# RWKV stage: value part, product with the inverse and 32x32 merges over two PSUM banks, U read in two halves

## The chip, the cores and the metric

The kernel runs on the 8 cores of one Trainium2 chip. All operands are fp32. The metric is device time in microseconds (us) of the slowest core, over one launch. Each core computes on its own; no data passes between cores.

## The reference

One inference step of a decoder trunk with two layers. Layer 0 projects the normalised input once into RWKV-7 columns, GLA columns and a gate; RWKV-7 time mixing (8 heads of 64) and GLA run side by side, and a joint output projection follows. Layer 1 is a gated causal convolution. The prompt has 2048 tokens, and each of 8 sample rows has 4.

Only the RWKV recurrence matters here. For each head, with a 64x64 state `S`:

```
def _rwkv_step(S, inp):
    r, w, k, v, kk, a = inp
    sa = einsum('bhvk,bhk->bhv', S, -kk)
    S = S * w[:, :, None, :] + sa[..., None] * (kk * a)[:, :, None, :] + v[..., None] * k[:, :, None, :]
    return S, einsum('bhvk,bhk->bhv', S, r)
```

## The kernel before, in words

The prompt is cut into 8 blocks of 256 tokens, and the sample is a ninth. The recurrence within a chunk of 64 tokens is solved in closed form, so that it becomes products of 64x64 matrices and one triangular inverse for each head and chunk. A block has 4 chunks, the sample 1: 33 chunks in all. The 8 heads lie as 4 tiles `u` of two heads `h` each.

The stage (`rwkv_step`) is a software pipeline over blocks. In step s, block e = s is projected (`project`, line 781: 9 jobs of 8 matmuls each) and made into keys and gains; for block i = s-1 the products of keys are formed (`products`, line 852) and its 32x32 diagonal blocks are inverted on POOL (lines 1397, 1400), with DMAs before and after; block c = s-2 is carried through the recurrence chunk by chunk (index q). The order on each engine is the order in which `tensor`, `scalar`, `vector` and `gpsimd` write it out. There is no planner: semaphores alone tie the engines together, and a wait on an engine holds back everything behind it there. DVE and ACT have lists (`pend`) of work for block e, taken up between the pieces of the recurrence.

For one chunk of block c the order on TensorE is: the value part (`value_part`, line 829) and the state part (line 963), which add up to R in the first 128 columns of two PSUM banks, PR and PU; the product of values into the change of the state (line 976); 8 matmuls of `project`; the product with the inverse (line 993), whose result U goes to columns 256 to 511; 8 more of `project`; the product of U into the change of the state (line 1013); the value part of the next chunk. On DVE: R is copied out (line 1341), pending work, U is copied out (line 1347, `v_U`), pending work, the new state in two operations (lines 1355 and 1360), pending work.

Before the chunks of a block, its inverse is completed from 32x32 blocks: `merge_left` (line 895), a copy of the result on ACT (line 1140), `merge` (line 904), a copy on DVE (line 1319).

A matmul with 64 rows of input and 64 columns of output uses a quarter of the array. Its row half is set by the partitions on which its inputs lie, its column half by those on which its output lies. In `value_part` and in line 993 both halves are `halves[u % 2]`, so two of the four quarters are used. The lists of matmuls are in the order TILES4, in which the two values of `u` alternate for one `h`, then for the other. A 64x64 fp32 matmul stands in the trace as two records; a 32x32 one too.

`turn_keys` (line 858) turns the keys of block i through the same two banks PU and PR at the start of a step, and waits at line 861 for a count of copies of R or U. Its results are copied on ACT (line 1123).

Of the kernel before, what the change touches and what calls it, by code (L numbers as in the profile page):

```python
# [27 lines left out]
ACT = mybir.ActivationFunctionType  # L28
# [9 lines left out]
BLK, C = 256, 64  # L38
# [9 lines left out]
RU, GU = 4, 2  # L48
# [16 lines left out]
INV = 32  # L65
# [22 lines left out]
def build(nc, A):  # L88
    ctx = ExitStack()
    with ctx:  # L90
# [85 lines left out]
        halves = [(0, 64), (64, 128)]  # L176
# [424 lines left out]
        def rwkv_step(step, B, Z, n0):  # L601
# [85 lines left out]
                                 p_inv=2 * (INV - 1), p_id=1)  # L687
            if c is not None:
                made_here.update(s_R=nch, s_U=nch, s_LV=nch, s_YS=len(outs), s_Y=len(outs), s_SU=nch, s_T1=1, s_X21=1, a_Y=2 * len(outs), a_T1=2,
                                 v_R=nch, v_U=nch, v_S=nch, v_Sn=nch, v_X21=2)  # L690

            def fill_of(x):
                return fill[x:x + 1]
# [29 lines left out]
            def packed(t):  # L723

                return t.rearrange("p (g h t) -> p h g t", h=2, t=C)

            TILES4 = [(u, h) for g in range(RU // 2) for u, h in ((2 * g, 0), (2 * g + 1, 0), (2 * g, 1), (2 * g + 1, 1))]

            def sync(sp):
# [36 lines left out]
            def tensor(pe):  # L766
# [56 lines left out]

                def value_part(q):

                    for u, h in TILES4:
                        lo, hi = halves[u % 2]
                        a = at(u, h)
                        mm = nc.tensor.matmul(PRS[lo:hi, h, col(u):col(u) + C], L2[lo:hi, q, a:a + C], VT[lo:hi, q, a:a + C],
                                              start=u < 2, stop=False, skip_group_check=True)  # L830
                    mm.then_inc(s_LV, 1)
# [24 lines left out]
                def turn_keys(q):  # L856

                    if q >= 2:
                        pe.wait_ge(a_bt, n0.a_bt + q - 1)
                    else:  # L860
                        pe.wait_ge((v_R, v_U)[q], (n0.v_R, n0.v_U)[q])
                        pe.wait_ge(a_Y, n0.a_Y)
                    dst = (PU, PR)[q % 2]
                    for x, src in enumerate((Bi, Ki)):
                        for g in range(RU // 2):
                            mm = nc.tensor.matmul(dst[:, x * 256 + g * P:x * 256 + (g + 1) * P], src[:, q, 2 * g:2 * g + 2, :].rearrange("p u t -> p (u t)"), ident,
                                                  start=True, stop=True, is_transpose=True, skip_group_check=True)
                    mm.then_inc(s_tr, 1)
# [15 lines left out]
                def merge_left():  # L884

                    pe.wait_ge(v_XA, n0.v_XA)
                    if i is not None:
                        pe.wait_ge(a_bt, n0.a_bt + ni)
                    else:
                        pe.wait_ge(v_U, n0.v_U)  # L890
                        pe.wait_ge(a_Y, n0.a_Y)
                    for x in range(4 * nch):
                        for up in range(2):
                            lo = up * C
                            mm = nc.tensor.matmul(PR[lo + INV:lo + C, x * INV:(x + 1) * INV], LT[lo:lo + INV, x, INV:C], XA[lo:lo + INV, x, :],
                                                  start=True, stop=True, skip_group_check=True)
                    mm.then_inc(s_T1, 1)

                def merge():
                    pe.wait_ge(a_T1, n0.a_T1 + 2)  # L900
                    for x in range(4 * nch):
                        for up in range(2):
                            lo = up * C
                            mm = nc.tensor.matmul(PR[lo:lo + INV, x * INV:(x + 1) * INV], T1[lo + INV:lo + C, x, :], XT[lo + INV:lo + C, x, INV:C],
                                                  start=True, stop=True, skip_group_check=True)
                    mm.then_inc(s_X21, 1)

# [39 lines left out]
                for q in range(nch if c is not None else 0):  # L947
# [42 lines left out]
                    for u, h in TILES4:  # L990
                        lo, hi = halves[u % 2]
                        a = at(u, h)
                        mm = nc.tensor.matmul(PR[lo:hi, 256 + a:256 + a + C], XT[lo:hi, q * 4 + (u // 2) * 2 + h, :], B["R"][q % 2][lo:hi, a:a + C],
                                              start=True, stop=True, skip_group_check=True)
                    mm.then_inc(s_U, 1)
                    if e is not None:
                        project(2 + 2 * q, MOST if q == NCH - 1 else range(KT))
                    for j in fill_of(2 * q + 1):
                        gla_project(j)
                    pe.wait_ge(v_U, n0.v_U + q + 1)  # L1000
                    if q in outs:

                        oc = out_place(c, q)
# [41 lines left out]
            def scalar(act):  # L1045
# [90 lines left out]
                if c is not None:  # L1136
                    act.wait_ge(s_T1, n0.s_T1 + 1)
                    for up in range(2):
                        lo = up * C + INV
                        nc.scalar.activation(T1[lo:lo + INV, 0:4 * nch, :], PR[lo:lo + INV, 0:4 * nch * INV].rearrange("p (x t) -> p x t", t=INV), ACT.Copy).then_inc(a_T1, 1)  # L1140
                if i is not None and ni > 1:
                    keep_values(1)
                pend = []
# [39 lines left out]
            def vector(dve):  # L1183
# [131 lines left out]
                if c is not None:  # L1315
                    dve.wait_ge(s_X21, n0.s_X21 + 1)
                    for up in range(2):
                        lo = up * C
                        nc.vector.tensor_copy(XT[lo:lo + INV, 0:4 * nch, INV:C], PR[lo:lo + INV, 0:4 * nch * INV].rearrange("p (x t) -> p x t", t=INV)).then_inc(v_X21, 1)
                pend = []  # L1320
                if e is not None:
                    mix(0)
# [16 lines left out]
                for q in range(nch if c is not None else 0):  # L1339
                    dve.wait_ge(s_R, n0.s_R + q + 1)  # L1340
                    nc.vector.tensor_copy(packed(B["R"][q % 2][:]), heads(PRS, 2)).then_inc(v_R, 1)
                    run_pending()
                    if step > SAMPLE:
                        for j in fill_of(2 * q):
                            gla_gate(j)
                    dve.wait_ge(s_U, n0.s_U + q + 1)
                    nc.vector.tensor_copy(B["U"][q % 2][:], PR[:, 256:512]).then_inc(v_U, 1)
                    run_pending()
                    if step > SAMPLE:
                        for j in fill_of(2 * q + 1):  # L1350
                            gla_gate(j)
                    dve.wait_ge(s_SU, n0.s_SU + q + 1)
                    if q:
                        dve.wait_ge(v_S, n0.v_S + q)
                    nc.vector.tensor_tensor(B["Sn"].rearrange("p (g y) v -> p y g v", y=2), heads(SSS, 2), S.rearrange("p (g y) v -> p y g v", y=2), ALU.add).then_inc(v_Sn, 1)
                    if q in outs:

                        dve.wait_ge(s_Y, n0.s_Y + q - outs[0] + 1)
                    dve.wait_ge(v_Sn, n0.v_Sn + q + 1)
                    nc.vector.tensor_tensor(S[:], B["Sn"][:], ebC[:, :, q:q + 1].to_broadcast([P, RU, C]), ALU.mult).then_inc(v_S, 1)  # L1360
                    run_pending()
# [786 lines left out]
```

## Time and profile before

| | us |
|---|---|
| median of 3 runs | 1066.06 |
| lowest, highest run | 1061.86, 1069.87 |
| span of the profiled execution (core 0, the slowest) | 1062.7 |
| spans of the 8 cores | 1045.1 to 1062.7 |
| TensorE busy (MATMUL) | 932.0 (88%) |
| VectorE busy | 490.2 (46%) |
| ScalarE busy | 341.5 (32%) |
| GpSimd busy | 260.4 (25%) |

The span runs from the first to the last instruction of the profiled execution; it is the only time that the page gives for it. Busy time of TensorE counts a record from its start to its modelled end, so that overlapping records count once. The RWKV stage takes up about 225 to 788 us of the span. "mean" of a group is the duration of one record, and overlapping records make the group's busy time less than count by mean.

### The profile page before, as it was taken

To read this page: it belongs to the slowest core of one execution; us is meant where nothing else is said; L and a number is where in the kernel's file an instruction comes from. 1 tells how busy PE (TensorE), PEld (TensorE's weight loads), DVE (VectorE), ACT (ScalarE), POOL (GpSimd) and SP (SyncE) were. 2 spreads that over 40 slices of the span, in tenths; PEclk is the share of its full clock that TensorE was granted. 3 is DMA by queue.
4 is the path that set the end of the run, shared out by engine and by line. 5 is a ranking of instruction groups with operands and counts; after the bars stand their busy time and mean duration, and the time that the engine had idled before them with its cause. 6 is when DMAs were issued, how large, how long until landed. Compare 5 with 4: busy or idle time off the path is not lost. (4 is left out here: it accounts for less than half of the span.)

```text
span 1062.7 us, 20388 instructions; the slowest of 8 cores (1045.1 to 1062.7 us)
## 1 busy us (share of the span) xinstructions
PE 932.0 (88%) x8566; PEld 704.1 (66%) x8566; DVE 490.2 (46%) x1060; ACT 341.5 (32%) x718; POOL 260.4 (25%) x596
## 2 busy tenths in 40 slices
PE   4998999989399999999897987988976898997886
PEld 2654557877287777777676766666755676775775
DVE  1222351354537365555628266222136103999642
ACT  3333322436125352524333352131123213220231
POOL 0000001007354362708272451804300000000003
PEclk9999999999699999999999999998967699998987
DMA  8599100011121213030201332141128284000001
GB/s 259 171 324 299 25 35 18 24 25 46 26 66 22 72 18 74 8 77 10 33 20 21 91 100 72 61 118 33 22 85 279 68 286 159 2 2 7 0 1 41
DMA packets 88928, 82.32 MB, mean 77 GB/s; under 512 B 64610, under 2 KB 81028, under 8 KB 87172
## 3 DMA queue, kind: packets, MB, share of 16 engines
q1 hardware_dynamic: 86388, 72.09, 24.1%
q10 hardware_dynamic: 2448, 8.91, 2.6%
q8 instruction: 68, 1.11, 0.4%
q14 instruction: 24, 0.20, 0.1%
HBM read 74.41 MB, written 6.58 MB: 76 GB/s over the span
## 5 line engine op out<-in xcount | busy, mean ns | idle before, releaser
L1397 POOL TENSOR_TENSOR It<-IL,X 128x126 f32<-128x126 f32 (+22 forms) x279 | 111.3, 399 | 260.4 <-DMA IL<-tmp_LX 239.2
L781 PE MATMUL bank<-block_lora_state,projection_weights 128*128 128x257 f32 x576 | 136.0, 386 | 3.8 <-DVE vx L1195 2.2
L1400 POOL TENSOR_TENSOR X<-X,It 128x126 f32<-128x126 f32 (+22 forms) x279 | 122.7, 440 | 21.9
L781 PEld LDWEIGHTS bank<-block_lora_state,projection_weights 128*128 128x128 f32 x576 | 106.0, 189 | 22.8 <-issue 4.5
L781 PE MATMUL bank<-odd_block,projection_weights 128*128 128x257 f32 x432 | 101.6, 385 | 4.1 <-DVE odd_block L1297 2.3
L781 PEld LDWEIGHTS bank<-odd_block,projection_weights 128*128 128x128 f32 x432 | 79.6, 189 | 18.5 <-DVE vx L1195 4.8
L1915 DVE SCALAR_TENSOR_TENSOR work<-work,ccw 128x256 f32<-128x256 f32 x192 | 76.8, 481 | 0.0
L1064 ACT ACTIVATE tmp<-bank,rpar 128x256 f32<-128x256 f32 x64 | 29.6, 470 | 144.0 <-PE bank L781 144.0
L820 PE MATMUL bank<-Hm,projection_weights 128*128 128x293 f32 (+1 forms) x272 | 73.9, 425 | 1.8 <-ACT work L1089 1.0
L296 PE MATMUL bank<-Wkg,xT 128*128 128x272 f32 x224 | 61.3, 431 | 10.0 <-DMA xT<-in_xp 9.3
L820 PEld LDWEIGHTS bank<-Hm,projection_weights 128*128 128x128 f32 (+1 forms) x272 | 49.9, 188 | 19.3 <-issue 5.1
L296 PEld LDWEIGHTS bank<-Wkg,xT 128*128 128x128 f32 x224 | 45.1, 207 | 23.3 <-DMA xT<-in_xp 9.3
L1749 PE MATMUL bank<-Hm,Wc 128*128 128x293 f32 (+1 forms) x240 | 58.5, 400 | 0.0
L1195 DVE SCALAR_TENSOR_TENSOR work<-bank,omm,tmp 128x256 f32<-128x256 f32 x32 | 15.4, 482 | 82.8 <-ACT tmp L1064 82.8
L1749 PEld LDWEIGHTS bank<-Hm,Wc 128*128 128x128 f32 x240 | 45.4, 189 | 11.5
L321 PE MATMUL bank<-xk,kd 128*128 128x512 f32 x112 | 51.8, 605 | 0.6 <-DVE kd L477 0.6
L1749 PE MATMUL bank<-Hm,projection_weights 128*128 128x293 f32 (+1 forms) x144 | 38.9, 433 | 10.0 <-DVE work L1898 7.6
L1997 POOL TENSOR_SCALAR block_lora_state<-rstd_r_residual,cvec 128x261 f32<-128x261 f32 x8 | 7.5, 942 | 161.5 <-DVE rstd_r_residual L1986 161.5
L1377 POOL MEMSET XT<- 128x1024 f32 x2 | 1.8, 953 | 179.1 <-POOLq L105 179.1
L852 PE MATMUL bank<-Zc,aa 64*64 64x64 f32 x512 | 16.1, 248 | 30.9 <-DVE Zc L1275 12.4
L1749 PEld LDWEIGHTS bank<-Hm,projection_weights 128*128 128x128 f32 x144 | 29.6, 208 | 18.8 <-DVE work L1898 8.0
L1663 PE MATMUL bank<-mixed,WO 128*128 128x293 f32 x128 | 34.4, 423 | 3.2 <-PEq L105 3.2
(318 smaller groups left out, 1557.8 us busy)
## 6 DMA issues: line engine op xcount, KB each, us to landing
projection_weights<-in_w_gla ACTq DMA_DIRECT2D x17, 512.0 KB
Wc<-in_w_odd SPq DMA_DIRECT2D x5, 1536.0 KB, 19.9
xk<-in_xt SPq DMA_DIRECT2D x6, 1024.0 KB, 10.0
xT<-in_xp SPq DMA_DIRECT2D x6, 1024.0 KB, 12.9
projection_weights<-in_w_rk SPq DMA_DIRECT2D x1, 4608.0 KB, 25.6
IL<-tmp_LX SPq DMA_DIRECT2D x18, 256.0 KB, 4.4
projection_weights<-in_w_odd SPq DMA_DIRECT2D x1, 4608.0 KB, 31.5
block_lora_state<-in_xp SPq DMA_DIRECT2D x4, 1028.0 KB, 8.4
```

The costliest lines, as they stand in the source:

```text
L296: mm = nc.tensor.matmul(psA[i % 2][:, 0:KGW], xT[g % 2][:, k, o:o + P], Wkg[:, k, :], start=(k == 0), stop=(k == KT - 1))
L321: mm = nc.tensor.matmul(psG[u][x][:, :], kd[i % 2][:, u * P:(u + 1) * P], xk[g % 3][:, h, x * 512:(x + 1) * 512], start=(i == 0), stop=(i ...
L781: mm = nc.tensor.matmul(pj(j)[:, 0:nproj], W[:, j, k * P:(k + 1) * P], rhs[:, k, :], start=(k == 0), stop=(k == KT - 1))
L820: mm = nc.tensor.matmul(PJ[j % 2][0:m, 0:MC], Wb[:, j % JO, x * P:x * P + m], Hm[:, x, :], start=(x == 0), stop=(x == KT - 1))
L852: mm = nc.tensor.matmul(PA[x % 2][h][lo:hi, o:o + C], src[hl:hh, q, u, :], Rt[hl:hh, u, r0:r0 + C] if own else Zi[hl:hh, q, u, :], start=T ...
L1064: nc.scalar.activation(dst[:, 0:n], src[:, 0:n], ACT.Copy, scale=m).then_inc(a_tmp, 1)
L1195: nc.vector.scalar_tensor_tensor(dst, now, om, before, ALU.mult, ALU.add).then_inc(v_mix, 1)
L1397: nc.gpsimd.tensor_tensor(It[:, 0:mc, 0:w], IL[:, j:j + 1, j + 1:INV].to_broadcast([P, mc, w]), X2[:, 0:mc, j:j + 1].to_broadcast([P, mc, ...
L1400: nc.gpsimd.tensor_tensor(X2[:, 0:mc, j + 1:INV], X2[:, 0:mc, j + 1:INV], It[:, 0:mc, 0:w], ALU.add).then_inc(p_inv, 1)
L1663: mm = nc.tensor.matmul(bank[t % 4][:, 0:MC], WO[:, x, t * P:(t + 1) * P], O[:, x, :], start=(x == 0), stop=(x == KT - 1))
L1749: mm = nc.tensor.matmul(dst[:, 0:MC - lo], w, H2[:, x, lo:MC], start=(x == 0), stop=(x == KT - 1))
L1915: nc.vector.scalar_tensor_tensor(a[:], src, cw[:, t, d:d + 1], a[:], ALU.mult, ALU.add).then_inc(Z["v_tap"], 1)
```

## The change

In the value part the matmuls are issued in another order, CROSSED: neighbours now differ in `u % 2` and in `h`, and thus in the bank, since `h` picks the bank there. The product with the inverse writes the half with `u % 2 = 0` to PR and the other to PU, where both went to PR. In the two merges, the results of the upper 64 partitions go to PU and those of the lower 64 stay in PR. The copies of the merges, two in number as before, read the bank that goes with their half. The copy of U becomes two copies of 64 partitions by 256 elements, one for each bank, and each counts on `v_U`; the waits on `v_U` are scaled to it, and `turn_keys` waits for U where it waited for R.

```diff
-                                 v_R=nch, v_U=nch, v_S=nch, v_Sn=nch, v_X21=2)
+                                 v_R=nch, v_U=2 * nch, v_S=nch, v_Sn=nch, v_X21=2)
...
+            CROSSED = [(u, (u + y) % 2) for y in range(2) for u in range(RU)]
...
                 def value_part(q):
-                    for u, h in TILES4:
+                    for u, h in CROSSED:
...
                     else:
-                        pe.wait_ge((v_R, v_U)[q], (n0.v_R, n0.v_U)[q])
+                        pe.wait_ge(v_U, n0.v_U)
                         pe.wait_ge(a_Y, n0.a_Y)
...
-                            mm = nc.tensor.matmul(PR[lo + INV:lo + C, x * INV:(x + 1) * INV], LT[lo:lo + INV, x, INV:C], XA[lo:lo + INV, x, :],
+                            mm = nc.tensor.matmul((PR, PU)[up][lo + INV:lo + C, x * INV:(x + 1) * INV], LT[lo:lo + INV, x, INV:C], XA[lo:lo + INV, x, :],
...
-                            mm = nc.tensor.matmul(PR[lo:lo + INV, x * INV:(x + 1) * INV], T1[lo + INV:lo + C, x, :], XT[lo + INV:lo + C, x, INV:C],
+                            mm = nc.tensor.matmul((PR, PU)[up][lo:lo + INV, x * INV:(x + 1) * INV], T1[lo + INV:lo + C, x, :], XT[lo + INV:lo + C, x, INV:C],
...
-                        mm = nc.tensor.matmul(PR[lo:hi, 256 + a:256 + a + C], XT[lo:hi, q * 4 + (u // 2) * 2 + h, :], B["R"][q % 2][lo:hi, a:a + C],
+                        mm = nc.tensor.matmul((PR, PU)[u % 2][lo:hi, 256 + a:256 + a + C], XT[lo:hi, q * 4 + (u // 2) * 2 + h, :], B["R"][q % 2][lo:hi, a:a + C],
...
-                    pe.wait_ge(v_U, n0.v_U + q + 1)
+                    pe.wait_ge(v_U, n0.v_U + 2 * q + 2)
...
-                        nc.scalar.activation(T1[lo:lo + INV, 0:4 * nch, :], PR[lo:lo + INV, 0:4 * nch * INV]...
+                        nc.scalar.activation(T1[lo:lo + INV, 0:4 * nch, :], (PR, PU)[up][lo:lo + INV, 0:4 * nch * INV]...
...
-                        nc.vector.tensor_copy(XT[lo:lo + INV, 0:4 * nch, INV:C], PR[lo:lo + INV, 0:4 * nch * INV]...
+                        nc.vector.tensor_copy(XT[lo:lo + INV, 0:4 * nch, INV:C], (PR, PU)[up][lo:lo + INV, 0:4 * nch * INV]...
...
-                    nc.vector.tensor_copy(B["U"][q % 2][:], PR[:, 256:512]).then_inc(v_U, 1)
+                    for x, (lo, hi) in enumerate(halves):
+                        nc.vector.tensor_copy(B["U"][q % 2][lo:hi, :], (PR, PU)[x][lo:hi, 256:512]).then_inc(v_U, 1)
```

## Rows read from the trace of the kernel before

**Rows 1.** Span and mean granted TensorE clock of the slowest core.

```profile
core 0: 1062.7 us, clock 0.940
```

**Rows 2.** A stretch: length, PE, PEld, DVE, ACT, POOL busy, clock, DMA share, GB/s.

```profile
404.00:463.00 59.00, 54.43 (x764) 42.99 (x764) 33.89 (x65) 23.60 (x40) 27.31 (x63) 1.00 0.20 42
```

**Rows 3.** TensorE's waits, 225 to 800 us: total us, times, longest.

```profile
PE bank L852 <- DVE L L1309: 12.3, 5, 7.8
PE bank L852 <- DVE rstd_r_residual L1370: 6.6, 3, 3.2
...
PE bank L963 <- DVE Sp L1360: 5.1, 10, 1.0
```

**Rows 4.** Groups of TensorE by shape, whole span: count, busy us, mean ns, idle before.

```profile
L829 PE MATMUL bank<-VT,L 64*64 64x64 f32 x528 | 23.1, 229 | 4.8 <-DVE XT L1319 3.1 <-ACT rstd_r_residual L1177 1.7
L993 PE MATMUL bank<-Rs,XT 64*64 64x64 f32 x528 | 22.9, 227 | 4.7 <-DVE Rs L1341 4.5
...
L1013 PE MATMUL bank<-Us,BKT 64*64 64x64 f32 x528 | 15.9, 232 | 0.0
...
L904 PE MATMUL bank<-XT,T1s 32*32 32x32 f32 x528 | 10.6, 193 | 2.0 <-ACT T1s L1140 1.3 <-issue 0.6
L895 PE MATMUL bank<-XA,LT 32*32 32x32 f32 x528 | 10.1, 191 | 7.5 <-ACT BKT L1123 6.4 <-DVE XA L1288 1.1
```

**Rows 5.** Timeline of line 993, windows ending at 489.64, 489.69, 489.985: start, us, count.

```profile
489.53 0.33 PE L993 MATMUL bank<-Rs,XT 64*64 64x64 f32 x3
489.53 0.33 PE L993 MATMUL bank<-Rs,XT 64*64 64x64 f32 x4
489.53 0.62 PE L993 MATMUL bank<-Rs,XT 64*64 64x64 f32 x14
```

**Rows 6.** Timeline of line 1013, windows ending at 483.06 and 483.125.

```profile
482.90 0.34 PE L1013 MATMUL bank<-Us,BKT 64*64 64x64 f32 x8
482.90 0.40 PE L1013 MATMUL bank<-Us,BKT 64*64 64x64 f32 x12
```

**Rows 7.** Timeline of line 798, window ending at 495.205, then whole.

```profile
494.67 0.70 PE L798 MATMUL bank<-xl,block_lora_state 64*128 64x256 f32 x4
494.67 1.14 PE L798 MATMUL bank<-xl,block_lora_state 64*128 64x256 f32 x8
```

**Rows 8.** Timeline of line 904, window ending at 470.085, then whole.

```profile
470.00 0.25 PE L904 MATMUL bank<-XT,T1s 32*32 32x32 f32 x4
470.00 1.20 PE L904 MATMUL bank<-XT,T1s 32*32 32x32 f32 x64
```

**Rows 9.** Two lines of DVE: ns min/median/max, first and last start, shapes.

```profile
L1347 DVE COPY Us<-bank x33: 407/415/425, 305.8 to 783.4; 128x256 f32<-128x256 f32 x33
L1319 DVE COPY XT<-bank x18: 279/679/689, 296.2 to 779.5; 32x512 f32<-32x512 f32 x16, 32x128 f32<-32x128 f32 x2
```

**Rows 10.** Timeline of DVE, 456.3 to 463.4 and one row of 455 to 512.

```profile
457.12 0.41 DVE L1347 COPY Us<-bank 128x256 f32<-128x256 f32 x1
457.46 1.21 DVE L1267 SCALAR_TENSOR_TENSOR aa<-aa,work 128x1024 f32<-128x1024 f32 x1
...
462.37 0.41 DVE L1308 COPY LT<-bank 128x256 f32<-128x256 f32 x1
462.70 0.41 DVE L1309 TENSOR_TENSOR L<-bank,K 128x256 f32<-128x256 f32 x1
...
494.43 0.48 DVE L1195 SCALAR_TENSOR_TENSOR work<-bank,omm,tmp 128x256 f32<-128x256 f32 x1 [2.52 <-ACT tmp L1064]
```

**Rows 11.** Timeline of TensorE, 455 to 512: the waits and neighbours that the sum uses.

```profile
485.23 0.46 PE L963 MATMUL bank<-Sp,Zc 64*64 64x64 f32 x16 [0.33 <-DVE Sp L1360]
...
490.14 3.75 PE L781 MATMUL bank<-odd_block,projection_weights 128*128 128x257 f32 x16
493.81 0.46 PE L1013 MATMUL bank<-Us,BKT 64*64 64x64 f32 x16
```

**Rows 12.** Timeline of TensorE at the sample's chunk, 783 to 789.

```profile
783.91 1.01 PE L1006 MATMUL bank<-rstd_r_residual,block_lora_state 64*64 64x64 f32 x13 [0.53 <-DVE Us L1347]
```

More of the change, by code:

```diff
@@ L1139, in scalar @@
                         lo = up * C + INV
-                        nc.scalar.activation(T1[lo:lo + INV, 0:4 * nch, :], PR[lo:lo + INV, 0:4 * nch * INV].rearrange("p (x t) -> p x t", t=INV), ACT.Copy).then_inc(a_T1, 1)
+                        nc.scalar.activation(T1[lo:lo + INV, 0:4 * nch, :], (PR, PU)[up][lo:lo + INV, 0:4 * nch * INV].rearrange("p (x t) -> p x t", t=INV), ACT.Copy).then_inc(a_T1, 1)
                 if i is not None and ni > 1:
@@ L1318, in vector @@
                         lo = up * C
-                        nc.vector.tensor_copy(XT[lo:lo + INV, 0:4 * nch, INV:C], PR[lo:lo + INV, 0:4 * nch * INV].rearrange("p (x t) -> p x t", t=INV)).then_inc(v_X21, 1)
+                        nc.vector.tensor_copy(XT[lo:lo + INV, 0:4 * nch, INV:C], (PR, PU)[up][lo:lo + INV, 0:4 * nch * INV].rearrange("p (x t) -> p x t", t=INV)).then_inc(v_X21, 1)
                 pend = []
```

## The prediction

> **What bounds the kernel now.** I first read the spans of the cores: core 0 is the slowest and its span is the one to explain [rows 1]. Then a stretch of one steady step of the RWKV stage: of 59.0 us TensorE is busy 54.4, DVE 33.9, ACT 23.6 and POOL 27.3, at a granted clock of 1.00, which is the 2.4 GHz level [rows 2]. So TensorE sets the pace here: time taken off its queue, or a stall put into it, goes to the end, while time added to DVE counts only where TensorE then waits for it. Third, the waits of TensorE say where it already does: for the products kept by DVE (12.3 us in 5 waits), for the own-token bonus (6.6 in 3) and for the new state (5.1 in 10) [rows 3]. Last, the groups of the four lines touched: 22.9 us busy for the product with the inverse and 23.1 for the value part, where another 64x64 group of the same 528 records takes 15.9 [rows 4]. The question of the whole case is whether that difference comes from the bank.
>
> **What the matmuls gain.** Look at how the records of line 993 start. Between a window that ends at 489.64 and one that ends at 489.69 one record is added to three, and the end of the group stays at 0.33: the third and fourth start within 0.01 us of each other [rows 5]. They are the two row halves, and both write PR. So two row halves already run at once in one bank. From 4 to 14 records the group grows from 0.33 to 0.62: five pairs in 0.29 us, 0.058 us a pair.
>
> Line 1013 adds four records in 0.06 us [rows 6]. It is faster since its matmuls reach all four quarters of the array, not since each quarter works faster: there, too, a quarter takes one record in about 0.06 us. Line 798 is the test of two banks: its two row halves write two different banks, and from 4 to 8 records, which is two pairs, it grows by 0.44 us, 0.22 for a pair of 256 columns [rows 7]. Scaled to 64 columns that is 0.055 us. So a pair in two banks costs 0.055 and a pair in one bank 0.058. The quarter of the array is what is taken; the change leaves every matmul in its quarter, and CROSSED still alternates between the same two.
>
> The merges show the same: 4 records to 64 take 0.95 us more, 30 pairs at 0.032 [rows 8], against 0.22 × 32/256 = 0.028 by line 798.
>
> The most that two banks can give by these rows: 8 pairs × 0.003 us × 66 groups (33 of each line) = 1.6 us, and 264 pairs in each merge line (528 records, [rows 4]) × 2 × 0.004 = 2.1 us, together 3.7 us. The difference may as well be a fixed part for each record, which scaling by columns hides; I take 0, the value of the row with the same shape. A loss here I exclude: no matmul is added and none changes its quarter.
>
> **What the second copy of U costs.** One copy of 128x256 becomes two of 64x256. The length goes with the elements per partition, not with the partitions: 0.415 us for 128x256, and 32-partition copies take 0.679 at 512 elements and 0.279 at 128, which puts 256 at 0.41 by interpolation [rows 9]. Neighbouring operations of this size on DVE overlap a little: 462.37 to 462.70, 0.33 us from start to start, and the operation after U starts 0.34 after it [rows 10]. So DVE gets 33 × 0.34 = 11.2 us more, the ends being 0 and 33 × 0.41 = 13.6 on the path.
>
> What hides it: behind the wait for U on TensorE's queue stand the product of U, the next value part and all later projections. In front of the wait lie 8 matmuls of `project`, 3.75 us from 490.14, and the product of U follows at 493.81 with no wait for DVE [rows 11]. In most chunks, therefore, U may be 0.34 us late and TensorE doesn't see it. In the first three chunks of a step DVE later runs dry, as at 494.43, where it stood idle 2.52 us for ACT [rows 10], and the delay is gone before the new state.
>
> Where the cover is missing, chunk by chunk:
> - The last chunk of a step. From U at 457.12 DVE works without a break to the first kept product at 463.1, for which TensorE's product in the next step waits [rows 10]. These are the four waits besides the 7.8 us one, which lies in a step whose predecessor has no U [rows 3]. Four steps by 0.34 are 1.36 us; in one of them the run is broken by a short wait for a DMA, which I don't subtract.
> - The same run ends in the bonus in two steps (two of the three waits on line 1370, the third is late in a nearly idle DVE) [rows 3]: 0.68.
> - One first chunk, where U was late behind other work and TensorE waited 0.33 at 485.23 for the new state [rows 11]: 0.34. The other nine waits for the state follow a mix that itself waited for ACT or PE.
> - The sample's chunk, where line 1006 waits 0.53 for U with nothing in between [rows 12]: 0.34.
>
> Sum: 2.7 us later. I take it as it is, since the rows name each place.
>
> **Edits at nothing.** The copies of the merges keep number and shape. `turn_keys(0)` now waits for the last U in place of the last R, but it stands behind two products, the second of which waits for a later DVE result (the state), so U is out by then. The merges write PU besides PR, but `merge_left` waits already for the last key copies, which free both banks; without that cover each would cost a wait of one ACT copy. DMAs and the queues of SP and POOL are untouched.
>
> The profiled span of 1062.7 becomes 1065.4; it stands 3.4 us below the median of the runs. On the median, 1066.06 + 2.7 = 1068.8 us. A measurement of this kernel can tell about 1% from no change.
>
> **Rivals.**
> Faster: the bank is what holds the groups back. Then lines 829 and 993 would come down to the 15.9 of line 1013, 7.2 + 7.0 us, and the merges to half, 5.3 + 5.1 [rows 4]: 24.6 less 2.7, some 1044 us. For it speaks that exactly the lines with one bank for both row halves are the slow ones; against it the pair that starts within 0.01 us in one bank [rows 5]. The Trainium skill, TensorEngine Tiling (Array Packing), section Gotcha 1: PSUM Pressure, says that different row tiles cannot access one PSUM bank at the same time; by that rule this rival is the forecast, and rows 5 disagree with it. Chance 0.07.
>
> Slower: U in two halves becomes the limit of the chain R, U, state. Its place is DVE between line 1347 and line 1360; its price is 0.41 us for each chunk whose slack is less than that, and up to 13.6 us: 1080 us. It decides once 26 of the 33 chunks are exposed (10.7 / 0.41), against the 8 that I find. For it: DVE works 33.9 of 59.0 us and in one piece at the end of each step. Against it: the 2.52 us idle in mid-step. Chance 0.06.
>
> The forecast, a change within 1% because the two halves already ran side by side and the copy is mostly covered, keeps 0.87.
>
> **Numbers.** Range 1060 to 1077: downwards the 3.7 us that two banks could give with no cost of the copy, and some 2 us as the runs of before spread by 4 around their median; upwards two thirds of the copy's upper end, 9 us, and the same 2. It leaves out both rivals. Faster by over 1% 0.07, within 0.87, slower 0.06.
>
> **What would show it.** After the change line 993 still adds a pair every 0.058 us, and the busy time of lines 829 and 993 stays near 23 us; if it falls towards 16, the faster rival holds. U shows 66 copies of about 0.41 on 64 partitions; copies of some 0.2 would take the cost away. The waits of TensorE for DVE at the ends of steps grow by about 0.3 each. Line 1013 waiting for U in many chunks would show the slower rival.

## The result and the profile after

The changed kernel takes 1069.8 us (median of 14 runs) where the kernel before, run beside it, takes 1065.6 (median of 14): the ratio is 1.0049, with a 95% interval of 1.0034 to 1.0064, or 5.2 us more. Some runs of both kernels fell into a slower state; the medians are over all 14, the ratio over the fast runs alone, so it isn't quite that of the medians. The change lies inside 1%, and the time inside the range; the forecast was 2.7 us more. So the sign and the kind were as forecast, and the size was not. The sections below look for the rest.

First the spans, as in [rows 1]: core, span, mean granted clock.

```profile
core 0: 1067.7 us, clock 0.942
```

The same core is the slowest, and its span grew by 5.0 us, about as much as the runs. Second, the groups of TensorE that the change touches, over the whole span of core 0 (columns as in [rows 4]), and the groups of line 994 on the timeline: once in a window ending at 493.665, once whole.

```profile
L830 PE MATMUL bank<-VT,L 64*64 64x64 f32 x528 | 23.1, 229 | 4.4 <-DVE XT L1320 2.7 <-ACT rstd_r_residual L1178 1.7
L994 PE MATMUL bank<-Rs,XT 64*64 64x64 f32 x528 | 22.9, 227 | 5.1 <-DVE Rs L1342 5.0
...
L905 PE MATMUL bank<-XT,T1s 32*32 32x32 f32 x528 | 10.9, 197 | 1.5 <-ACT T1s L1141 1.3 <-issue 0.2
L896 PE MATMUL bank<-XA,LT 32*32 32x32 f32 x528 | 10.0, 191 | 7.4 <-ACT BKT L1124 6.3 <-DVE XA L1289 1.1
...
493.50 0.33 PE L994 MATMUL bank<-Rs,XT 64*64 64x64 f32 x4
493.50 0.68 PE L994 MATMUL bank<-Rs,XT 64*64 64x64 f32 x16
```

Against [rows 4] nothing moved: 23.1 and 22.9 us as before, the merges 10.9 and 10.0 for 10.6 and 10.1. Six pairs take 0.35 us, 0.058 a pair, as in [rows 5]. The second bank is worth nothing here.

Third, what TensorE waits for from 225 to 800 us in core 0 (total us, times, longest).

```profile
PE bank L853 <- DVE Zc L1276: 13.8, 6, 10.0
PE bank L853 <- DVE L L1310: 12.6, 5, 7.6
PE bank L853 <- DVE rstd_r_residual L1372: 7.5, 3, 3.7
PE bank L964 <- DVE Sp L1362: 6.4, 14, 1.0
...
PE bank L1014 <- DVE Us L1349: 0.7, 2, 0.4
```

Against [rows 3] the waits for the bonus (line 1372) grew by 0.9 and those for the new state (line 1362) by 1.3; those for the kept products (line 1310) stand at 12.6 for 12.3. The waits for Zc (line 1276, 1275 before) were two in the kernel before:

```profile
PE bank L852 <- DVE Zc L1275: 12.4, 2, 10.0
```

The four new ones, 1.4 us in all, stand one at each of the four ends of steps priced below. Two waits for U (line 1014), 0.7 us in all, are new too: one in a first chunk, one in the last chunk of the eighth step. But waits move from one line to another, and one that grows may only replace the next, so I price the places by the time between two marks instead.

Fourth, DVE at the end of a step in core 0, the stretch that answers to [rows 10].

```profile
459.48 0.47 DVE L1196 SCALAR_TENSOR_TENSOR vx<-bank,omm,tmp 128x256 f32<-128x256 f32 x1
459.87 0.86 DVE L1349 COPY Us<-bank 64x256 f32<-64x256 f32 x2
460.77 1.23 DVE L1268 SCALAR_TENSOR_TENSOR aa<-aa,work 128x1024 f32<-128x1024 f32 x1
461.91 1.22 DVE L1276 TENSOR_TENSOR Zc<-work 128x1024 f32<-128x1024 f32 x1
463.16 0.43 DVE L1357 TENSOR_TENSOR Sn<-bank,Sp 128x256 f32<-128x256 f32 x1
```

And of the kernel before the rows behind line 1267, which [rows 10] leaves out:

```profile
458.59 1.22 DVE L1275 TENSOR_TENSOR Zc<-work 128x1024 f32<-128x1024 f32 x1
459.72 0.41 DVE L1355 TENSOR_TENSOR Sn<-bank,Sp 128x256 f32<-128x256 f32 x1
460.17 0.42 DVE L1360 TENSOR_TENSOR Sp<-Sn,ebC 128x256 f32<-128x256 f32 x1
460.51 1.43 DVE L1288 STREAM_TRANSPOSE XA<-XT 32x512 f32<-32x512 f32 x2
461.97 0.48 DVE L1195 SCALAR_TENSOR_TENSOR vx<-bank,omm,tmp 128x256 f32<-128x256 f32 x1
```

Here stands what I had wrong. From the start of U to the start of the next operation it was 457.12 to 457.46, 0.34 us [rows 10]. Now it is 459.87 to 460.77, 0.90: the second copy costs 0.56 us, where I had put 0.34 and, as the upper end, 0.41. Each copy is as long as forecast:

```profile
L1349 DVE COPY Us<-bank x66: 403/422/429, 305.8 to 794.8; 64x256 f32<-64x256 f32 x66
```

That is line 1349 over the whole span: 422 ns in the median of 66, 415 for 128 partitions in [rows 9]. So the loss lies between the operations: two copies of 0.42 and the operation behind them follow each other with no overlap. And Sn starts 1.25 us after Zc; before it was 458.59 to 459.72, 1.13.

Last, the groups at line 963 (964 after) that open and close the last chunk of a step, the kernel before first and then the changed one: start, us, and the wait ahead.

```profile
394.00 0.46 PE L963 MATMUL bank<-Sp,Zc 64*64 64x64 f32 x16 [0.40 <-DVE Sp L1360]
...
415.79 0.46 PE L963 MATMUL bank<-Sp,Zc 64*64 64x64 f32 x16
```

```profile
396.26 0.46 PE L964 MATMUL bank<-Sp,Zc 64*64 64x64 f32 x16 [0.40 <-DVE Sp L1362]
...
418.75 0.46 PE L964 MATMUL bank<-Sp,Zc 64*64 64x64 f32 x16
```

21.79 us became 22.49: one end of a step costs 0.70 here, twice my 0.34. From these marks, the first record of that line in each chunk, I worked out three lengths in every core's trace: the sum of the four steady ends (from the fourth chunk of a step to the first of the next, four steps), the one at the start of the eighth step, and the whole stretch of five steps that holds them. They are means over eight cores.

| us | four ends | into the eighth step | all five steps |
|---|---|---|---|
| before | 86.83 | 24.32 | 296.7 |
| after | 89.38 | 26.82 | 301.9 |
| difference | 2.55 | 2.50 | 5.2 |

So within this stretch the loss sits in these five places, and the rest of it, the first three chunks of each step, gains or loses 0.2. Four ends cost 0.64 each. The fifth costs four times as much, for the most part by the clock (below). The end into the ninth step and the sample lie behind the stretch and come last.

### The profile page after: what moved, and what is told of

Read it like the earlier page. It is cut to its first block and busy times, and to the rows that moved or that the text cites. A ratio compares the mean times of both kernels' runs of the same rounds, so it can differ in the third digit from the quotient of the medians.

```text
span 1067.7 us, 20421 instructions; the slowest of 8 cores (1058.6 to 1067.7 us)
## 1 busy us (share of the span) xinstructions
PE 930.6 (87%) x8566; PEld 701.8 (66%) x8566; DVE 507.3 (48%) x1093; ACT 341.6 (32%) x718; POOL 258.1 (24%) x596
## 3 DMA queue, kind: packets, MB, share of 16 engines
q1 hardware_dynamic: 86388, 72.09, 23.4%
## 5 line engine op out<-in xcount | busy, mean ns | idle before, releaser
L1402 POOL TENSOR_TENSOR X<-X,It 128x126 f32<-128x126 f32 (+22 forms) x279 | 118.9, 426 | 21.9
L853 PEld LDWEIGHTS bank<-Zc,aa 64*64 64x64 f32 x512 | 11.7, 146 | 40.8 <-DVE Zc L1276 16.3
## 6 DMA issues: line engine op xcount, KB each, us to landing
projection_weights<-in_w_rk SPq DMA_DIRECT2D x1, 4608.0 KB, 27.9
projection_weights<-in_w_odd SPq DMA_DIRECT2D x1, 4608.0 KB, 28.2
```

What stands on the lines that cost most here:

```text
L853: mm = nc.tensor.matmul(PA[x % 2][h][lo:hi, o:o + C], src[hl:hh, q, u, :], Rt[hl:hh, u, r0:r0 + C] if own else Zi[hl:hh, q, u, :], start=T ...
L1402: nc.gpsimd.tensor_tensor(X2[:, 0:mc, j + 1:INV], X2[:, 0:mc, j + 1:INV], It[:, 0:mc, 0:w], ALU.add).then_inc(p_inv, 1)
```

## The experiments

Four theories. **A**: on DVE a neighbour that begins on another partition doesn't overlap with the one before it, so a second copy over the other 64 rows costs 0.56 us, and it costs time at the ends of steps only. **B**: it is the second bank that costs or gains. **C**: any second copy costs that, or every chunk pays alike. **D**: part of the loss is the clock of TensorE after a longer wait.

**One copy, two banks for the rest.** U goes to PR alone and is read by one copy; the merges and the crossed order stay as changed.

```diff
-    nc.tensor.matmul((PR, PU)[u % 2][lo:hi, 256 + a:256 + a + C], ...
+    nc.tensor.matmul(PR[lo:hi, 256 + a:256 + a + C], ...
...
-    for x, (lo, hi) in enumerate(halves):
-        nc.vector.tensor_copy(B["U"][q % 2][lo:hi, :], (PR, PU)[x][lo:hi, 256:512]).then_inc(v_U, 1)
+    nc.vector.tensor_copy(B["U"][q % 2][:], PR[:, 256:512]).then_inc(v_U, 1)
```

> The changed kernel, but U goes to one bank for both row halves again and is read by one copy of 128x256; the crossed order of the value part and the two banks of the merges stay. Theory A (the time lost is all in the second copy of U: DVE operations on different sets of partitions do not overlap, so that a pair of half copies takes 0.90 us from its start to the next operation, against 0.33 for one copy): the time of the kernel before, ratio 1.000, that is 5 us less than the changed kernel; lines 829 and 904 keep 23.1 and 10.6 us busy. Theory B (the second bank costs or gives something of its own): 1.003 or more if it costs; 0.997 or less if the crossed order and the merges gain what the forecast bounded at 3.7 us.

Measured: 0.9998 (0.9953 to 1.0042); four ends 86.76, as before. Its groups of TensorE in core 1:

```profile
L994 PE MATMUL bank<-Rs,XT 64*64 64x64 f32 x528 | 23.4, 230 | 5.2 <-DVE Rs L1342 5.0
L830 PE MATMUL bank<-VT,L 64*64 64x64 f32 x528 | 23.1, 229 | 4.8 <-DVE XT L1320 3.1 <-ACT rstd_r_residual L1178 1.7
```

Line 994 with one bank takes 23.4 us, no more and no less than with two within half a microsecond. The loss at the ends goes away with the second copy; the merges and the order show no part in it. The ratio alone would not say so, as its interval reaches 1.0042.

**The second copy alone, one bank.** The kernel before, with U read in two halves of 64 partitions out of PR.

```diff
-    nc.vector.tensor_copy(B["U"][q % 2][:], PR[:, 256:512])...
+    for lo, hi in halves:
+        nc.vector.tensor_copy(B["U"][q % 2][lo:hi, :], PR[lo:hi, 256:512])...
```

> The kernel before, all results in the banks as before, but U is read out of the one bank by two copies of 64 partitions. Theory A: as slow as the changed kernel, ratio 1.005, about 5 us more than before, and 0.90 us from the start of the pair to the next operation. Theory B (two banks make the pair slow): the half copies overlap as other neighbours on DVE do, 0.67 us from the start of the pair to the next operation, ratio at most 1.003.

Measured: 1.0037 (1.0004 to 1.0069); four ends 89.53, into the eighth step 26.06. DVE at the end of a step in core 2:

```profile
463.33 0.86 DVE L1348 COPY Us<-bank 64x256 f32<-64x256 f32 x2
464.22 1.22 DVE L1267 SCALAR_TENSOR_TENSOR aa<-aa,work 128x1024 f32<-128x1024 f32 x1
```

0.89 us from the copies to the next operation with both in one bank: the whole effect of the change, without its banks. The interval of the ratio would leave B room (at most 1.003); the trace and the ends don't, so B falls.

**Two copies side by side.** The kernel before, with U in two copies of 128 columns, each over all partitions.

```diff
+    for x in range(2):
+        nc.vector.tensor_copy(B["U"][q % 2][:, x * P:(x + 1) * P], PR[:, 256 + x * P:256 + (x + 1) * P])...
```

> The kernel before, but U is read by two copies of 128 partitions and 128 columns each. Theory A: neighbours on the same partitions overlap, each copy takes about 0.28 and the pair some 0.40 to 0.45 us from its start to the next operation, 0.1 more than one copy; at 8 exposed places 0.8 us in all, ratio 1.001. Theory C (any second copy with its own count costs the same): ratio 1.005 as in the changed kernel.

Measured: 0.9972 (0.9930 to 1.0013); four ends 86.70, as before (the stretch of five steps is 298.0, and the 1.3 more lie at the start of the eighth step, where four cores had a lower clock; on that below). DVE in core 2:

```profile
458.44 0.47 DVE L1348 COPY Us<-bank 128x128 f32<-128x128 f32 x2
458.83 1.21 DVE L1267 SCALAR_TENSOR_TENSOR aa<-aa,work 128x1024 f32<-128x1024 f32 x1
```

Two copies, but 0.39 us to the next operation: against 0.34 for one, a second copy of this kind costs 0.05. It isn't the number of copies, so that part of C falls. This run alone would not say whether the partitions or the length of each copy matters, since these are half as long; two of the next runs do.

**Four copies.** The changed kernel, with four copies of 32 partitions, as long each as one of 128.

```diff
+    for x in range(4):
+        lo, hi = x * INV, (x + 1) * INV
+        nc.vector.tensor_copy(B["U"][q % 2][lo:hi, :], (PR, PU)[x // 2][lo:hi, 256:512])...
```

> The changed kernel, but U is read by four copies of 32 partitions. Theory A: four operations without overlap, about 1.8 us from the first to the next operation, 1.45 more than in the kernel before; at the 8 exposed places 11.6 us, and some chunks whose slack is below 1.4 us join them, so 12 to 18 us more than before, ratio 1.011 to 1.017. Theory B (two banks): little more than the changed kernel, ratio 1.005 to 1.008.

Measured: 1.0173 (1.0115 to 1.0231); four ends 92.93, 6.1 more than before or 1.52 an end. DVE in core 5:

```profile
466.24 1.76 DVE L1350 COPY Us<-bank 32x256 f32<-32x256 f32 x4
468.03 1.22 DVE L1268 SCALAR_TENSOR_TENSOR aa<-aa,work 128x1024 f32<-128x1024 f32 x1
```

1.79 us for four, 1.45 more than for one: three more copies at 0.48. With the 0.11 by which Sn comes later, 1.45 makes 1.56, and 1.52 was measured at an end. The cost of an end follows what DVE loses, as A has it. The whole, 1.0173, lies just above the 1.011 to 1.017 that A gave.

**Which chunks pay.** The changed kernel, split at the last chunk of a step only, and split everywhere else only; the other chunks write U to PR and read it in one copy.

```diff
+    COND = q == NCH - 1        # the other kernel: q < NCH - 1
...
-    (PR, PU)[u % 2][lo:hi, 256 + a:256 + a + C]
+    (PR, PU)[u % 2 if COND else 0][lo:hi, 256 + a:256 + a + C]
...
-    for x, (lo, hi) in enumerate(halves):
+    for x, (lo, hi) in enumerate(halves if COND else [(0, P)]):
```

> The changed kernel, but only in the last chunk of a block does U go to two banks and get read by two half copies; the first three chunks and the sample use one bank and one copy. Theory A (the extra DVE time counts where DVE works without a break to something that TensorE waits for, which is mostly the end of a step): 6 of the 8 exposed places stay, 6 x 0.57 to 0.70 = 3.4 to 4.2 us more than before, ratio 1.003 to 1.004, most of the loss of the changed kernel. Theory C (every chunk pays alike, 5.2/33 = 0.16 us): 8 chunks, 1.3 us, ratio 1.001.

> The changed kernel, but in the last chunk of a block U goes to one bank and is read by one copy; the first three chunks and the sample use two banks and two half copies. Theory A: the sample and one or two first chunks stay, 0.6 to 1.7 us more than before, ratio 1.001 to 1.002. Theory C: 25 of 33 chunks, 3.9 us, ratio 1.004.

Measured: last chunk only 1.0068 (1.0034 to 1.0103), four ends 90.22, and 89.59 in the median core (one core, which alone shows a lower clock there, has 95.35); first chunks only 1.0046 (1.0027 to 1.0064), four ends 86.57. The traces put the whole loss of the ends on the copies at the last chunks and none on the others: +2.8 and -0.3 us in the median core. The ratio of the first kernel lies above what A gave (1.003 to 1.004) and its interval overlaps that of the change, so the split of the loss rests on the traces. With first chunks only the five steps take 297.5 us, 0.8 more than before, all of it at the start of the eighth step (25.15). The time of that kernel missed what A gave, 1.001 to 1.002; hence the control below.

**Order of the partitions.** The changed kernel, with each half read in two copies of 128 columns: rows 0 to 63 twice, then rows 64 to 127 twice.

```diff
     for x, (lo, hi) in enumerate(halves):
+        for y in range(2):
+            nc.vector.tensor_copy(B["U"][q % 2][lo:hi, y * P:(y + 1) * P], (PR, PU)[x][lo:hi, 256 + y * P:256 + (y + 1) * P])...
```

> The changed kernel, but each half of U is read by two copies of 64 partitions and 128 columns: lower, lower, upper, upper. Theory A (no overlap between neighbours on different partitions): start to start about 0.20 us within a half and 0.31 between the halves, in the same run. If it were the number of partitions below 128 that stops the overlap, 0.31 throughout. If it were a change of the bank, the same as theory A; that is told apart by the half copies out of one bank.

Of this kernel there is a single run, 1077.5 us, from which I take no time. The trace is what counts: DVE in core 7, in windows ending at 459.25, 459.35, 459.7 and 460.3, so that each row holds one copy more.

```profile
459.10 0.27 DVE L1350 COPY Us<-bank 64x128 f32<-64x128 f32 x1
459.10 0.47 DVE L1350 COPY Us<-bank 64x128 f32<-64x128 f32 x2
459.10 0.79 DVE L1350 COPY Us<-bank 64x128 f32<-64x128 f32 x3
459.10 1.00 DVE L1350 COPY Us<-bank 64x128 f32<-64x128 f32 x4
460.13 1.23 DVE L1268 SCALAR_TENSOR_TENSOR aa<-aa,work 128x1024 f32<-128x1024 f32 x1
```

Four equal copies. The second, on the same rows, adds 0.20 us; the third, on other rows, 0.32; the fourth, on the same rows as the third, 0.21. Shape, length and operation are alike; between the second and the third the partitions change, and with them the bank. The two halves out of one bank lost as much (0.89 us to the next operation), so the change of partitions is what separates the 0.32 from the 0.20. Then the next operation, which begins at row 0 again, starts 0.03 after the last copy has ended. This is the run that shows A most directly. Fewer rows alone don't cost the overlap: the first half, rows 0 to 63, starts 0.08 ahead of the end of `vx` on 128 rows (459.87 against 459.48 + 0.47), and the transpose on rows 0 to 31 starts 0.08 ahead of the end of Sp (460.51 against 460.17 + 0.42). Whether it is where an operation begins, or that it takes up rows which the one before it left out, no run here tells apart.

**Taking time out of the same place.** If what DVE does between U of the last chunk and the next step's products is what costs, then time taken out there must come back as a gain. The kernel before, with the two 32-partition transposes of line 1288 as one over 128 partitions, half of which nothing reads; and the changed kernel with the same edit.

```diff
-    for up in range(2):
-        lo = up * C
-        nc.vector.transpose(XA[lo:lo + INV, 0:4 * ni, :], XTi[lo:lo + INV, 0:4 * ni, 0:INV]).then_inc(v_XA, 1)
+    nc.vector.transpose(XA[:, 0:4 * ni, :], XTi[:, 0:4 * ni, 0:INV]).then_inc(v_XA, 1)
```

> The kernel before, and the transposes of line 1288, two of 32 partitions by 512 elements at the end of each step, are made by one on 128 partitions; the blocks that it turns besides are read by nobody. Theory A: the pair takes 1.43 us today and one operation 0.7 as its length goes with the elements per partition, so DVE's run at the end of a step is 0.73 us shorter; in 6 or 7 steps TensorE waits for that run, so 4 to 5 us less than before, ratio 0.995 to 0.996. If the end of a step is set by something else (DMA of the inverse, PE), no change: 1.000.

> The changed kernel with the two transposes of line 1288 made by one on 128 partitions. It takes about as much out of DVE's run at the end of a step (0.7 us) as the second copy of U puts in. Theory D (part of the changed kernel's loss is the clock: at the start of the eighth step TensorE waits 3.67 us instead of 3.00, and 6 of 8 cores then show a granted clock of 0.5 for 3.4 to 6.8 us, 2 to 3.4 us lost): the wait is back near 3.0, the clock stays at 1.00 there in 7 or 8 cores, and from the state part of chunk 0 to that of chunk 20 the mean over the cores is about 296.5 us as before (301.9 in the changed kernel); ratio to the kernel before 1.000. Theory A alone, without the clock: the five ends of steps give back 3.5 us, 298.4 us.

Measured: on the kernel before 0.9979 (0.9960 to 0.9998), four ends 83.23; on the changed kernel 0.9992 (0.9974 to 1.0010), four ends 85.80. DVE in core 6 and TensorE's waits from 225 to 800 us of the first:

```profile
461.01 0.71 DVE L1286 STREAM_TRANSPOSE XA<-XT 128x512 f32<-128x512 f32 x1
461.65 0.44 DVE L1195 SCALAR_TENSOR_TENSOR vx<-bank,omm,tmp 128x256 f32<-128x256 f32 x1
...
PE bank L852 <- DVE L L1307: 6.5, 1, 6.5
...
PE bank L852 <- DVE rstd_r_residual L1368: 4.9, 3, 2.3
```

One transpose takes 0.71 us for 1.43, and `vx` starts 0.64 us behind its start for 1.46. Of the five waits for the kept products one is left, and that is the long one; the bonus waits 4.9 us in place of 6.6 [rows 3]. An end of a step gains 0.90 (86.83 to 83.23), and on the changed kernel also 0.90 (89.38 to 85.80): the two edits add up, so they act on one queue with no slack at that place. The time came out less than expected, 0.2% for 0.4 to 0.5, since the slowest core of a run gains less than the mean one: over the runs behind the ratio the mean of the cores' spans fell by 4.3 us and the slowest one's by 2.5. It is still the one version whose interval lies wholly below the kernel before.

**Control.** The kernel before, unchanged, and the first-chunks kernel again beside it.

> The kernel before, unchanged, timed as if it were a variant. It shows how far the time of the slowest of 8 cores moves with no change: ratio 1.000, and an interval that holds 1 if these intervals may be trusted for differences below 0.5%. From the last chunk's state part to the next step's first one: 21.8 us in the middle steps.

> The kernel with half copies in the first three chunks and in the sample only, once more, beside the control. Theory A: 0.6 to 1.7 us more than before, ratio 1.001 to 1.002; the earlier 1.0046 was movement of the slowest core elsewhere. Theory C, or a cost of first chunks that my reading of the trace missed: again 1.004 to 1.005, with the control at 1.000.

Measured: 0.9992 (0.9963 to 1.0020) for the control, and 0.9997 (0.9970 to 1.0024) for the first chunks, with four ends at 86.46. The 1.0046 did not come back, while the ends stood at 86.5 both times: what the first run of it showed came from elsewhere than the ends. The control's five steps agree with the first profile of before to 0.1 us, so the table of marks is steadier than the ratios, and I rest the places on it. Why the first-chunks kernel took longer the first time is open.

## Why the prediction was right and where it was not

**The matmuls gain 0: held.** Busy times, and the 0.058 us a pair, stand where they stood, and with one bank for U as with two. The faster rival is out. By the Trainium skill, TensorEngine Tiling (Array Packing), section Gotcha 1: PSUM Pressure, two row tiles in one bank could not run together. The four records in 0.33 us of [rows 5], and the same 0.33 after the bank was split, differ from it for this kernel's row halves, which write different partitions of the bank.

**The second copy, +0.34 us at each exposed place: the step that failed.** I took 0.34 from neighbours that run over the same 128 partitions, where the pitch is shorter than the operation. The halves begin on different partitions, and there the next operation starts some 0.03 after the end of the one before. The overlap is missing both from the first half to the second and from the second to the next operation, so the term is 0.56: some 0.45 for the second copy and the gap ahead of it, 0.11 for the overlap that the one copy had with the operation behind it. My upper end, 0.41, was too low as well: I had bounded it by the length of one operation and had not seen that the split also takes that overlap away. The trace of before held neighbours that show it: the two transposes of line 1288, on rows 0 to 31 and 64 to 95, take 1.43 us, and `vx` starts 0.03 behind them.

Then Sn comes 0.11 later behind Zc in every kernel that reads U of the last chunk by rows, and in none that reads it whole or by columns; the two first-chunk kernels are among the latter. Together that is 0.67, and 0.64 is measured at an end. The traces show what the 0.11 is: before, Sn starts 0.08 ahead of the end of Zc in all 48 places of the eight cores, after it starts 0.03 behind it in all 48. It is the overlap once more, two operations later. aa and Zc, in between, read no bank; Sn is the first operation behind the upper half that does. In the first chunks the first to read a bank is often line 1196 (1195 before), behind line 1298 (1297): where it follows at once it starts 0.03 behind that one's end in all eight places of after, and 0.08 ahead of it in both places of before. So what seems to count for a read of a bank is the rows of the last read of a bank. That is a reading of the traces; no run changed this alone.

**Which places: mostly held.** The four ends pay, as said, each with a new wait for Zc. The sample pays: TensorE's wait for U there grew from 0.53 [rows 12] to 0.98 (timeline of core 0), 0.45 where I said 0.34.

```profile
795.28 1.01 PE L1007 MATMUL bank<-rstd_r_residual,block_lora_state 64*64 64x64 f32 x13 [0.98 <-DVE Us L1349]
```

The single first chunk that I had at 0.34 pays in core 0:

```profile
486.63 0.46 PE L1014 MATMUL bank<-Us,BKT 64*64 64x64 f32 x16 [0.32 <-DVE Us L1349]
...
489.20 0.46 PE L964 MATMUL bank<-Sp,Zc 64*64 64x64 f32 x16 [0.57 <-DVE Sp L1362]
```

TensorE waits 0.32 for U and then 0.57 for the state, where it waited 0.33 for the state alone [rows 11], and from mark to mark this chunk takes 11.55 us for 11.02. On the mean of the cores it can't be told from none: outside these five passages the stretch grew by 0.2 us, and the two profiles of the kernel before differ there by 0.3. With first chunks only it grew by 0.3 and, beside the control, by 0.4; so the first chunks together pay about half a microsecond at the most. The slower rival needed 26 exposed chunks and is out.

**The ends before the bonus: size off, for a reason I had not seen.** At the start of the eighth step, TensorE in core 0, windows 582.2 to 583.4 of before and 583 to 593 of after:

```profile
582.29 0.46 PE L852 MATMUL bank<-Zc,aa 64*64 64x64 f32 x16 [3.00 <-DVE rstd_r_residual L1370]
```

```profile
587.35 0.46 PE L853 MATMUL bank<-Zc,aa 64*64 64x64 f32 x16 [3.67 <-DVE rstd_r_residual L1372]
587.61 0.44 PE L853 MATMUL bank<-Zc,t 64*64 64x64 f32 x16
...
590.21 0.71 PE L853 MATMUL bank<-Zc,aa 64*64 64x64 f32 x16
590.69 0.65 PE L853 MATMUL bank<-Zc,t 64*64 64x64 f32 x16
```

The wait grew by 0.67, as an end of a step does. But 2.9 us later the groups of 16 start 0.48 apart, where the first two start 0.26 apart. The windows of after, core 0 (columns as in [rows 2]), show why:

```profile
583.00:587.00 4.00, 0.69 (x6) 0.47 (x4) 3.84 (x8) 0.47 (x1) 0.00 (x0) 1.00 0.00 0
587.00:588.40 1.40, 1.05 (x64) 1.05 (x64) 0.40 (x2) 0.00 (x0) 0.00 (x0) 1.00 0.00 0
588.60:592.00 3.40, 3.40 (x44) 2.94 (x43) 1.51 (x5) 1.19 (x2) 0.00 (x0) 0.50 0.00 0
593.00:600.00 7.00, 6.17 (x180) 5.28 (x180) 1.70 (x4) 2.26 (x4) 0.00 (x0) 1.00 0.32 48
```

For 3.4 us the granted clock is 0.50, the 1.2 GHz level, though TensorE has no idle time in that stretch; around it the clock is 1.00. In the profiled run of after six of eight cores have this at this place, in that of before none. The passage into the eighth step takes 24.0 to 24.8 us in every core of before, 24.7 in the two cores of after without the low clock and 26.8 to 28.2 in the others. If the second copy takes some 0.7 of its 2.50 us, as in the wait, the rest, 1.8, is the clock. The split isn't sharp: the wait has two lengths some 0.7 apart (2.25 and 3.00 before, 2.94 and 3.67 after), three cores of eight had the longer one before and six after, and so the mean wait grew by 0.95. Why a core has one or the other is open.

How sure is the link to the wait? I took that wait and the mean granted clock of the passage from every core of all 13 profiled kernels, 104 pairs.

| wait for the bonus | cores | clock below 1.00 |
|---|---|---|
| 1.4 to 2.3 us | 40 | 6 |
| 2.8 to 3.1 us | 39 | 19 |
| 3.3 to 3.9 us | 25 | 24 |

So the longer TensorE stood before it, the more often the clock fell; four of the six in the first line are cores whose clock was low over their whole span (0.92). In the third line stand six cores of after and none of before. That speaks for D, as a relation over cores and not as a run in which the wait alone was changed. The wait doesn't decide alone. With one transpose, on the kernel before, two cores had the low clock after 2.1 us, on the changed one three after 2.79, where I had expected none or one (its five steps take 296.7 us; D gave 296.5, and A alone 298.4, but with 0.90 an end in place of 0.70 A alone gives 297.4, so this doesn't tell the two apart); the control has one core with it, and before has none with three cores at 3.0.

**The second bonus end: size off here too.** I had put 0.34 at the end into the ninth step too. That passage, with the fourth chunk of the eighth step, takes 28.06 us on the mean of the cores before, 28.28 in the control and 29.32 after: 1.0 to 1.3 more. In core 0 TensorE waits 3.43 for the bonus there, for 3.18 before, and ahead of it for U of the last chunk:

```profile
648.52 0.46 PE L1014 MATMUL bank<-Us,BKT 64*64 64x64 f32 x16 [0.41 <-DVE Us L1349]
```

Seven of eight cores of after have such a wait at this place, no core of before. A low clock lies in this passage in seven cores of before and in all eight of after, so I don't split the figure, and it is less sure than the four ends: this passage takes 27.9 to 28.7 us in the kernels that read the last chunk whole or by columns, the two with one transpose aside, and 28.7 to 29.9 in those that read it by rows.

**The sum in new terms**: four ends at 0.64, the fifth at 0.7, the sample 0.45: 3.7 us that follow from the second copy by its pitch, and 1.8 us in the profiled run by the clock, 5.5 together; with the end into the ninth step 6.5 to 6.8. Measured are 5.2, so the terms don't close, and that 5.5, or the 5.2 of the five steps alone, comes near it may be chance. The marks are means over the cores, and the time is that of the slowest: in the profiled runs the mean span grew from 1055.6 to 1063.7 us, the slowest core's by 5.0. The clock's share is taken from one profiled run of each kernel and may differ in others.

## What to carry to other kernels

Before a copy is split by partitions, look at where its neighbours on DVE begin: the pitch of operations on the same partitions is not that of operations that move from one half to the other, and a price has to be read from neighbours that move. Split by columns where a split is needed, and don't give an engine's operation away for a second bank until the trace shows that records wait for the first one. An end of a phase in which one engine works without a break, while the other waits, pays or gains for every edit alike: here 0.64 lost by one more copy and 0.90 won by one transpose less.

## What the runs showed of the hardware that I had not expected

- A copy of 64x128 on DVE takes 0.27 us by itself; from start to start two of them take 0.20 us on the same 64 partitions and 0.30 where the second moves to the other 64. With 256 elements it is 0.33 on the same partitions [rows 10] and 0.44 from one half to the other.
- A 32-partition copy takes as long as one of 64 or 128 (0.420, 0.422 and 0.415 us at 256 columns), so four of them cost 1.79 us on DVE.
- TensorE's granted clock was 1.00 during a wait of 3.67 us and 0.50 for 3.4 us of the unbroken work that followed it; after waits of 3.3 us and more 24 of 25 cores had a stretch like this.
- The loss of overlap can come later than the next operation: behind a copy that ended on the upper rows, the first operation that read a bank started 0.03 us after the end of the one in front, where before it started 0.08 ahead of it, though two operations over 128 rows lay between (48 of 48 places each).
